# Experts in six quads of 32 rows among pairs, instead of twelve triples

### Which function is being tuned?

```python
def swiglu(h, w_gate, w_up, w_down):
    return (jax.nn.silu(h @ w_gate) * (h @ w_up)) @ w_down
...
def moe(h, w_router, router_bias, w_eg, w_eu, w_ed, w_sg, w_su, w_sd):
    ...
    _, eidx = lax.top_k(jnp.where(emask > 0, sel, NEG_INF), TOP_K)   # TOP_K = 8 of N_EXPERTS = 64
    gw = jnp.take_along_axis(scores, eidx, axis=-1)
    gw = gw / jnp.sum(gw, axis=-1, keepdims=True) * ROUTED_SCALE
    routed = routed_experts(h, eidx, gw.astype(h.dtype), w_eg, w_eu, w_ed)   # D_MODEL 1024, EXPERT_FF 256
    return routed + swiglu(h, w_sg, w_su, w_sd)
```

### Which lines change?

The pass has 24 groups as before and the same numbers of strips of 64 and 32 rows, but the triples (64, 32, 32) become pairs, and in every fourth group four strips of 32 rows stand together. The loops over the experts of a group go over `tiles(widths)`, which cuts every strip to the narrowest width of the group; for a pair and for a quad that gives the strips themselves. The signal that frees a down slot is given by the last tile of its strip.

```diff
-PAIR, TRIPLE = (64, 64), (64, 32, 32)
+PAIR, QUAD = (64, 64), (32, 32, 32, 32)
 FIRST = (PAIR, PAIR)
-PASS = (PAIR, TRIPLE) * 12
+PASS = (PAIR, PAIR, PAIR, QUAD) * 6
...
+        def tiles(widths):
+
+
+            w = min(widths)
+            return [(e, a, a + w) for e, (lo, hi) in enumerate(bounds(widths)) for a in range(lo, hi, w)]
+
...
-                        for e, (a, z) in enumerate(cols):
+                        for e, a, z in tiles(widths):
                             m = mm(HB[a:z, :], xg[b][:, t, i % 2 * P + a:i % 2 * P + z],
                                    gu_view(gu[e][0])[:, :, t, :], t == 0, t == KT - 1, tile_position=(0, a))
...
-                            for e, (a, z) in enumerate(cols):
+                            for e, a, z in tiles(widths):
                                 m = mm(YB[half][a:z, :], hT[:, ft * P + a:ft * P + z],
                                        down_view(down[e][0])[:, ft, half * 512:half * 512 + 512], ft == 0, ft == 1,
                                        tile_position=(0, a))
-                                if half and ft and e < len(widths) - 1:
+                                if half and ft and e < len(widths) - 1 and z == cols[e][1]:
                                     m.then_inc(ring_free[down[e][0]], 1)
```

### What did one profiled run look like?

How to read it: one execution, slowest core, us unless ns; L and a number is a source line. 1 busy time by engine, 2 the same in 40 slices (tenths; PEclk the granted TensorE clock), 3 DMA queues, 4 the chain that set the end, 5 groups by cost and what they waited for, 6 DMA issues and landing times.

```text
span 1853.0 us, 21890 instructions
## 1 busy us (share of the span) xinstructions
PE 1761.6 (95%) x8320; PEld 815.8 (44%) x8320; DVE 606.6 (33%) x1259; ACT 390.6 (21%) x832; POOL 9.9 (1%) x22
## 2 busy tenths in 40 slices
PE   6999999999999999999979999999999999999995
PEld 3477767433233323333334877563333333333331
DVE  1774435322122212221276643452222222222224
ACT  1014403222122212221120333222212222222221
POOL 0000000000000000000000000000000000000000
PEclk9999998999999999999989999999999999999998
DMA  9997225786888688868669932458888887888680
GB/s 380 401 398 273 102 91 204 306 342 272 351 343 345 272 351 342 345 273 348 267 242 402 390 129 91 191 193 322 340 339 340 340 340 314 335 368 343 276 338 23
DMA packets 102103, 540.32 MB, mean 292 GB/s; under 512 B 8544, under 2 KB 8560, under 8 KB 51696
## 3 DMA queue, kind: packets, MB, share of 16 engines
q1 hardware_dynamic: 99760, 529.58, 71.3%
q0 software_dynamic: 2240, 9.35, 1.4%
HBM read 537.83 MB, written 1.06 MB: 291 GB/s over the span
## 4 chain that ended last, share of the span: by engine, by line
PE 84%; DMA 6%; DVE 4%; SPq 4%; issue 1%; ACT 1%; PEldq 0%; DVEq 0%; ACTq 0%
PE ps L604 82%; DMA ring<-in_w_exp_up 5%; SPq L504 3%; DVE parts L1257 1%; DMA ring<-in_w_ada 1%; ACT wide L1077 1%; PE ps L996 1%; PE ps L819 0%; SPq L565 0%; PE ps L664 0%; PE ps L999 0%; DVE wide L1573 0%; DVE wide L1434 0%; DVE bst L1442 0%; PE ps L781 0%
## 5 line engine op out<-in xcount | busy, mean ns | idle before, releaser
L604 PE MATMUL ps<-ring,mid 128*64 128x512 f32 (+2 forms) x2208 | 663.8, 611 | 25.1 <-DMA ring<-in_w_exp_up 21.6
L604 PEld LDWEIGHTS ps<-ring,mid 128*64 128x64 f32 (+2 forms) x2208 | 159.1, 131 | 518.4 <-issue 514.8
L604 PE MATMUL ps<-ring,small 128*64 128x512 f32 (+2 forms) x1280 | 310.8, 566 | 3.2 <-DMA ring<-in_w_ada 3.0
L604 PE MATMUL ps<-uT,ring 128*128 128x256 f32 (+1 forms) x1024 | 209.9, 363 | 3.5 <-ACT wide L1077 3.3
L604 PEld LDWEIGHTS ps<-uT,ring 128*128 128x128 f32 x1024 | 176.9, 196 | 32.1 <-issue 7.5
L1077 ACT ACTIVATE small<-ps 128x256 f32<-128x256 f32 (+2 forms) x150 | 61.1, 407 | 592.6 <-PE ps L604 579.2
L604 PEld LDWEIGHTS ps<-mid,wide 128*128 128x128 bf16 x1344 | 150.6, 145 | 54.5 <-issue 42.8
L604 PE MATMUL ps<-mid,wide 128*128 128x256 bf16 x1344 | 168.8, 277 | 1.3 <-ACT mid L1077 1.3
L1626 DVE TENSOR_TENSOR small<-small,ps 128x256 f32<-128x256 f32 x52 | 21.9, 421 | 434.1 <-ACT small L1077 434.1
L604 PEld LDWEIGHTS ps<-ring,small 128*32 128x32 f32 (+1 forms) x1280 | 70.7, 126 | 204.7 <-issue 195.2
L1635 DVE SCALAR_TENSOR_TENSOR wide<-ps,wslot,wide 128x512 f32<-128x512 f32 x104 | 78.1, 751 | 239.4 <-ACT wide L1077 239.4
(11 more groups left out here) (175 smaller groups left out, 816.2 us busy)
## 6 DMA issues: line engine op xcount, KB each, us to landing
ring<-in_w_exp_gate SPq DMA_DIRECT2D x128, 1024.0 KB, 10.0
ring<-in_w_exp_up SPq DMA_DIRECT2D x128, 1024.0 KB, 8.8
ring<-in_w_exp_down SPq DMA_DIRECT2D x128, 1024.0 KB, 9.5
ring<-in_w_ada SPq DMA_DIRECT2D x56, 1024.0 KB, 15.1
ring<-in_w_in SPq DMA_DIRECT2D x40, 1024.0 KB, 11.6
ring<-in_w_o SPq DMA_DIRECT2D x8, 1024.0 KB, 6.7
ring<-in_w_br_fox SPq DMA_DIRECT2D x4, 1024.0 KB, 15.0
ring<-in_w_br_dil SPq DMA_DIRECT2D x4, 1024.0 KB, 18.1
```

The source lines that it names most:

```text
L604: return nc.tensor.matmul(dst, lhsT, rhs, start=start, stop=stop, **kw)
```

### How fast was the old version?

| | |
|---|---|
| time, median of 3 runs | 1850.2 us (1847.22 to 1850.25) |
| profiled execution | 1854.76 us, span 1853.0 us, mean granted TensorE clock 0.977 |
| PE busy | 1761.6 us (95%) |
| DVE busy | 606.6 us (33%) |
| ACT busy | 390.6 us (21%) |
| DMA | 540.32 MB, mean 292 GB/s |
| chain that ended last | PE 84%, DMA 6%, DVE 4%, SPq 4% |

### What was expected?

TensorE was taken to bound the expert pass, 552 us a layer, then weight loads at 447 to 472 us; saving 80 to 105 us a layer, 160 to 210 in two, gave 1650 us, range 1620 to 1695.

### Did it help?

Faster: a run takes 12.2% less time than it did.

The kernel takes 1622.95 us (median of 4 runs, 1620.54 to 1625.77) against 1850.12 us before: ratio 0.8776, 95% interval 0.8759 to 0.8793.

What follows compares the result with a forecast made beforehand.

Steps and rivals of the forecast that it cites:

- The kernel is bound by TensorE where the change acts: Pass over 60 experts: TensorE sets the time, a pair taking 16.36 us and a triple 29.62 us, twelve of each 552 us.
- The triple loses its time to the mix of widths: Float32 matmuls of a triple: gate and up 15.90 us against a pair's 7.09, down 8.01 against 3.65.
- A quad should cost about what a pair does, since narrow tiles overlap: Groups of four 32-column tiles: about 16.4 us each, so TensorE needs 24 x 16.4 = 394 us a layer.
- The path then moves to the weight loads: Expert pass after the change: loading 188.7 MB takes 447 us a layer at 422 GB/s, 472 us at 400 GB/s.
- The frees come early enough that the queue itself should hardly idle: Load queue around a quad, which fills the whole ring of twelve pieces: slots free early enough to keep loads going.
- TensorE will stand before each quad and briefly behind it: At each quad, which needs eight of its twelve pieces before starting: TensorE waits before it and briefly after; no size given.
- A layer saves 80 to 105 us: Expert pass of each layer: 552 - 447 = 105 us saved at best, about 80 at worst; two layers 160 to 210.
- the best case in this sum: Both layers' expert passes: 105 us saved in each, 210 us in two.
- The full ring at the start of a pass gives a little back: Start of each expert pass: the already full ring gives back a little time; no size given.
- the forecast's best: Weight loads of the expert pass at 422 GB/s, 447 us a layer for 188.7 MB.
- The emptier ring at the end may be felt in the following layer: End of each expert pass: the ring is emptier, which the following layer may feel; no size given.
- The way to the other side, four narrow tiles one after another at 1914 us: Quads: tiles run serially at 0.886 us each, a quad takes 48.2 us, kernel 1914 us; slower was given 0.04.

### Why was the prediction right, and where it was off?

The main cause is that float32 matmuls on tiles of 64 columns and of 32 columns do not run at the same time on TensorE, while tiles of one width do. It is shown by the old grouping with nothing but its triples' wide strip cut in two: gate and up of a triple fell from 15.90 to 7.07 us, and the kernel took 1624.18 us, as with the whole change (1622.95). It is shown from the other side by giving the mix back to two of the three pairs in every four groups of the new kernel: their gate and up went from 7.1 to 15.9 us with the wide tile first or last, and the kernel took 1928.64 us. The number of tiles does not matter: gate and up took 7.04 us with three tiles of 32 columns and 7.07 us with four. That fits the Trainium skill, TensorEngine Tiling (Array Packing), Available Configurations, which lists 128x64 (2 tiles) and 128x32 (4 tiles) as separate configurations of the array.

A round is four groups, after the change three pairs and a quad.

- **The kernel is bound by TensorE where the change acts.** Right: it was busy 196.34 of 200 us in a stretch of the pass, with the DMA engines at 82%.
- **The triple loses its time to the mix of widths.** Right. It had been read from a pair at 7.09 us against a triple at 15.90 us alone; the two runs above made it a cause. The 15.9 us can be split, as an estimate: eight steps of one wide matmul alone and of two narrow ones together are 8 x 2 x 0.886 = 14.2 us (0.886 us is an eighth of the pair's 7.09), and 1.7 us is over, about 0.1 us for each change of width.
- **A quad should cost about what a pair does, since narrow tiles overlap.** Right: gate and up took 7.07 us and down 3.64 us, against 7.09 and 3.65. The Trainium skill, TensorE: Matmul & The Clock Gate, Part 3: Packing small matmuls, gives a pack of tiles the time of one matmul and about 4 ns for each further tile. The trace agrees that tiles of one width share the time of one; the 4 ns do not show in it, as four tiles cost no more than two.
- **The path then moves to the weight loads.** Right, with a limit. A round takes 77.9 us with the DMA engines 98% busy at 405 GB/s; its 31.5 MB at that rate are 77.7 us. The two passes take 455 and 454 us, inside the predicted 447 to 472. With half of each down weight left out of the loads of the last layer, a sixth of the bytes, a round there became 5.5 us shorter, and not the 12.5 us down to TensorE's own 65.4 us. So a second limit stands right behind the loads. With triples in place of quads in that run four groups were another 1.7 us shorter, so the quad's use of the whole ring is a small part of it; the rest was not isolated.
- **The frees come early enough that the queue itself should hardly idle.** Nearly: once a round no load is issued until the quad's gate and up have ended, and the rate falls from about 420 GB/s for some 6 us, which costs about 3 of the 77.9 us.
- **TensorE will stand before each quad and briefly behind it.** Right, but the wait behind is no shorter: 3.84 us before and 3.85 us behind in the round shown, and the clock falls with it. The granted clock was 0.80 on average from 1283 to 1300 us, a mix of full speed (2.4 GHz) and half (1.2 GHz), and the 7.04 us of gate and up became 10.04. As the loads set the time there, this stretch should cost little by itself; no run isolates it.
- **A layer saves 80 to 105 us.** Here the size was off: in the profiled executions it saved 117.2 and 113.3 us. The measured 1622.95 us lie below the 1640 us of the best case in this sum, and inside the stated range only because that began at 1620. The term mis-sized is the time before. It was put at 552 us a layer, the pass without a wait; it really took 573 and 567 us. TensorE already waited for expert weights six times, 21.6 us in all, and each wait left a stretch of low clock behind it:

```profile
1753.50 17.52 PE L604 MATMUL ps<-ring,mid 128*64 128x512 f32 x48 [2.61 <-DMA ring<-in_w_exp_up]
...
L604 PE MATMUL ps<-ring,mid 128*64 128x512 f32 (+2 forms) x2208 | 663.8, 611 | 25.1 <-DMA ring<-in_w_exp_up 21.6
```

This triple took 17.52 us instead of 15.90. The 37 us of both in two layers were to be read from the profile and were not in the sum. With 570 us in place of 552 and its own 447 to 472 us for the loads, the sum gives 1604 to 1654 us; with the measured 455 us it gives 1850 - 2 x (570 - 455) = 1620 us.
- **The full ring at the start of a pass gives a little back.** Right, and it was no small term: the first three pairs and the last quad of a pass took 66.1 us together where a round takes 77.9, so a pass took 455 us and not six rounds, 467 us. These 12 us a layer fit weights that had landed before the pass began. They make up for a rate below the forecast's best: at the measured 405 GB/s the 188.7 MB alone are 466 us.
- **The emptier ring at the end may be felt in the following layer.** It was not: the stretch between the two layers' groups is 302.7 us before and 302.5 after.
- **The way to the other side, four narrow tiles one after another at 1914 us,** did not occur.

Each of 24 triples took 13.26 us more than a pair (29.62 - 16.36). So 24 x 13.26 = 318 us of TensorE's work went away in two layers, and 230 us of it show in the two passes. The other 88 us became waits for weights and slow stretches behind them: the two passes are 124 us above their work now, and were 37 us before.

### What carries over to other kernels?

Where matmuls share the array by columns, look at the shapes that stand in one run of them: one wide tile among narrow ones cost more than twice the time of the step, and cutting it in two, with a third more matmuls, gave it all back. The regrouping was not needed for that. When work goes off a busy engine, sum the new bound from bytes and the rate of a saturated stretch, and take the time before from measured ends, with its waits, not from the clean groups.

### What was not expected of the hardware?

- A pair cut in four narrow tiles, with twice the matmuls and weight loads into the array, takes the same time: 7.07 us for gate and up against 7.09. The number of tiles and their weight loads were free here.
- Cutting the loads from memory by a sixth in the last layer, with TensorE's work unchanged, freed only 5.5 of 12.5 us a round, with a DMA share that fell only from 0.98 to 0.91. Of what is left over TensorE's 65.4 us, only a small part (72.4 against 70.7 us) goes with the quad's twelve pieces.
